# Decay matrix of a Mamba-2 (SSD) stage built from transposed sums and float32r products, and loads at the entries of two other stages reordered

## The edit

The cumulated sums of dA were spread over the partitions by eight fp32 products a tile (the column of dA, broadcast, times the triangle), which stood between the projection's groups 0 and 1; VectorE subtracted each row's own sum and added the mask, and ScalarE took one exponential of the whole. Now one fp32 product gives the sums transposed, with the eight heads on partitions 0 to 7 and again on 32 to 39; ScalarE copies them out rounded to float32r and VectorE replaces the second set by what the rounding left. Behind the projection's group 1 two float32r products put the mask into PSUM and eight more, with a 0/1 column as weights, add a head's sums to it. ScalarE takes eight exponentials from PSUM with the negated sum as bias. Its copies of xs and b_tok stand behind them.

Four of the loads of h tiles move from the start of the q/k/v projection to the end of the SSD branch, into memory that the SSD weights held. In the output projection the loads of modulation rows, of zeros and of the first expert's weights stand behind the loads of the first mix and x tiles, the weights a quarter at each of steps 1, 3, 5 and 7, and the second half of w_out is rounded and split a step later.

```diff
...
         lf = sb("lf", [P, H])
-        dt, dA = sb("dt", [P, H]), sb("dA", [P, H])
+        dt, dA = sb("dt", [P, H]), sb("dA", [P, 64])
+        pick, acT, neg_ac = sb("pick", [64, H], F32R), sb("acT", [64, P], F32R), sb("neg_ac", [P, H])
+        ident_r, mask_r = sb("a_ident_r", [P, P], F32R), sb("a_mask_r", [P, P], F32R)
         e_in, e_out = sb("e_in", [P, 3 * H]), sb("e_out", [P, 3 * H])
...
+        ac_done, ac_rounded, ac_split, neg_ac_ready, masks_ready = map(sem, ("ac_done", "ac_rounded", "ac_split", "neg_ac_ready", "masks_ready"))
+        p_ac = p_y[0:64, 256:384]
...
             step(LAST, nxt=False)
+            sp.wait_ge(proj_done, 3 * NT)
+            sp.wait_ge(h_stored, 32 * 8)
+            for pair, tile in ((0, 0), (1, 2)):
+                qkv_weights.load_h(sp, c, pair, tile, qh_loaded)
             sp.wait_ge(zx_ready, 3 * LAST + 3)
...
                 if back:
-                    pe.wait_ge(seg_ready, i)
+                    pe.wait_ge(decay_ready, i)
                 for k in range(KD):
...
                     pe.wait_ge(st_ready, i)
-                    pe.matmul(p_s[:, 0:H], c.tri[:], dA[:], start=True, stop=True)
-                    pe.matmul(p_s[:, H:2 * H], c.ones[:], dA[:], start=True, stop=True)
+                    pe.matmul(p_ac, dA[:], c.tri[:], start=True, stop=True).then_inc(ac_done, 1)
+                    pe.matmul(p_s[:, 0:H], c.tri[:], dA[:, 0:H], start=True, stop=True)
+                    pe.matmul(p_s[:, H:2 * H], c.ones[:], dA[:, 0:H], start=True, stop=True)
                     pe.transpose(p_lft, lf[:], c.ident[:]).then_inc(s_done, 1)
-
-                    pe.wait_ge(conv_first, i)
-                    for hh in range(H):
-                        last = pe.matmul(p_h[:, hh * P:(hh + 1) * P], dA[:, hh:hh + 1].to_broadcast([P, P]), c.tri[:],
-                                         start=True, stop=True)
-                    last.then_inc(at_done, 1)
                 if front:
                     project(i, 1, back)
                 if back:
+                    pe.wait_ge(conv_first, i)
+                    pe.wait_ge(masks_ready, 1)
+                    pe.wait_ge(ac_split, i)
+                    for b in range(2):
+                        four = slice(b * 512, b * 512 + 512)
+                        pe.matmul(p_h[:, four].rearrange("p (h t) -> p h t", t=P), ident_r[:], mask_r[:].unsqueeze(1).to_broadcast([P, 4, P]), start=True, stop=False)
+                        for hh in range(4 * b, 4 * b + 4):
+                            last = pe.matmul(p_h[:, hh * P:(hh + 1) * P], pick[:, hh:hh + 1].to_broadcast([64, P]), acT[:], start=False, stop=hh % 4 == 3)
+                    last.then_inc(at_done, 1)
 
...
                 if back:
+                    act.wait_ge(ac_done, i)
+                    act.activation(acT[:], p_ac, ACT.Copy).then_inc(ac_rounded, 1)
+                    act.wait_ge(ein_ready, i)
+                    act.activation(e_out[:], e_in[:], ACT.Exp).then_inc(e_ready, 1)
+                    act.wait_ge(neg_ac_ready, i)
+                    act.wait_ge(at_done, i)
+                    if not (isinstance(i, int) and i == 1):
+                        act.wait_ge(m_ready, i - 1)
+                    for hh in range(H):
+                        last = act.activation(seg[:, hh, :], p_h[:, hh * P:(hh + 1) * P], ACT.Exp, bias=neg_ac[:, hh:hh + 1])
+                    last.then_inc(decay_ready, 1)
                     act.wait_ge(xs_T, i)
                     act.activation(xs[:], p_xs[:], ACT.Copy).then_inc(xs_ready, 1)
                     act.wait_ge(btok_T, i)
                     act.activation(b_tok[:], p_y[:, 0:P], ACT.Copy).then_inc(btok_ready, 1)
-                    act.wait_ge(ein_ready, i)
-                    act.activation(e_out[:], e_in[:], ACT.Exp).then_inc(e_ready, 1)
-                    act.wait_ge(seg_ready, i)
-                    act.activation(seg[:], seg[:], ACT.Exp).then_inc(decay_ready, 1)
                 if front:
...
                     dve.tensor_tensor(e_in[:, 2 * H:], e_in[:, H:2 * H], e_in[:, 0:H], ALU.subtract).then_inc(ein_ready, 1)
-                    dve.wait_ge(at_done, i)
-                    for hh in range(H):
-                        last = dve.scalar_tensor_tensor(out=seg[:, hh, :], in0=p_h[:, hh * P:(hh + 1) * P], scalar=e_in[:, hh:hh + 1],
-                                                        in1=c.neg_ts[:], op0=ALU.subtract, op1=ALU.add)
-                    last.then_inc(seg_ready, 1)
+                    if not (isinstance(i, int) and i == 1):
+                        dve.wait_ge(decay_ready, i - 1)
+                    dve.tensor_scalar(neg_ac[:], e_in[:, 0:H], -1.0, None, ALU.mult).then_inc(neg_ac_ready, 1)
+                    dve.wait_ge(ac_rounded, i)
+                    dve.tensor_tensor(acT[32:64, :], p_ac[32:64, :], acT[32:64, :].bitcast(F32), ALU.subtract).then_inc(ac_split, 1)
                 if nxt:
...
                     dve.wait_ge(decay_ready, i)
+                    dve.wait_ge(btok_ready, i)
                     for g in range(2):
...
                     dve.tensor_copy(dt[rows, :], t(0)[rows, 0:H])
-                    dve.tensor_tensor(dA[rows, :], t(0)[rows, 0:H], c.neg_a[rows, :], ALU.mult).then_inc(dt_ready, 1)
+                    dve.tensor_tensor(dA[rows, 0:H], t(0)[rows, 0:H], c.neg_a[rows, :], ALU.mult)
+                    dve.tensor_tensor(dA[rows, 32:32 + H], t(0)[rows, 0:H], c.neg_a[rows, :], ALU.mult).then_inc(dt_ready, 1)
                 if nxt:
...
             dve.memset(state[:], 0.0).then_inc(st_ready, 1)
+            dve.memset(dA[:], 0.0)
+            dve.tensor_tensor(pick[:], c.ident[0:64, 0:H], c.ident[0:64, 32:32 + H], ALU.add)
+            dve.tensor_copy(ident_r[:], c.ident[:])
+            dve.tensor_copy(mask_r[:], c.neg_ts[:]).then_inc(masks_ready, 1)
             dve.sem_inc(y_ready, 1)
...
         self.raw_early, self.lo_early = self.overlay(nc, ctx, "early", EARLY)
+        with nc.sbuf_tensor("b_h_hi", [P, 3, 2, KD, P], F32R) as self.h_hi, nc.sbuf_tensor("b_h_lo", [P, 3, 2, KD, P], F32R) as self.h_lo:
+            pass
 
...
         sb = lambda n, s: ctx.enter_context(nc.sbuf_tensor(n, s, F32R))
+        self.h_place = ctx.enter_context(nc.sbuf_tensor("b_h_place", [P, 2, 3, 2, KD, P], F32))
         self.hi = sb("wb_hi", [P, KD, WB])
         self.raw_late, self.lo_late = self.overlay(nc, ctx, "late", KD - EARLY)
-        self.h_hi, self.h_lo = sb("b_h_hi", [P, 3, 2, KD, P]), sb("b_h_lo", [P, 3, 2, KD, P])
 
...
         refill[last] = (pair, tile, count)
-    arrived = {(0, 0): 1, (0, 1): 1, (1, 2): 1, (1, 0): 2, (2, 1): 2, (2, 2): 2, (3, 0): 3, (3, 1): 3, (4, 2): 3}
+    arrived = {(0, 0): 0, (0, 1): 0, (1, 2): 1, (1, 0): 1, (2, 1): 1, (2, 2): 2, (3, 0): 2, (3, 1): 2, (4, 2): 3}
     sums = [(0, SEQ), (TP, TK), (SEQ, TP)]
...
         def _(sp):
-            weights.load_h(sp, c, 0, 0, h_loaded[0])
-            weights.load_h(sp, c, 1, 2, h_loaded[1])
             for k in range(EARLY, KD):
...
                 for pair in pairs:
-                    if (n, pair) not in seen:
+                    if arrived[n, pair] and (n, pair) not in seen:
                         pe.wait_ge(h_loaded[pair], 32 * arrived[n, pair])
...
 
+        EARLY_AT = (1, 3, 5, 7)
         LASTB = len(Router.BATCHES) - 1
...
                     load_x(t + 1, 1 - s)
+                if t == -1:
+                    for g in range(2):
+                        for r, m in enumerate((M_G1, M_SC2, M_SH2)):
+                            sp.dma_start(rows[:, g, r, :], mod_row(c, g, m)).then_inc(small_loaded, 16)
+                if t == 0:
+                    sp.wait_ge(iotas, 1)
+                    sp.dma_start(c.slot_tok.rearrange("(p b) o -> p (b o)", p=P), empty[:].rearrange("p b o -> p (b o)")).then_inc(zeroed, 16)
+                    sp.dma_start(c.x2[TP:, :].rearrange("p (j d) -> p j d", d=P), c.zeros[:].unsqueeze(1).to_broadcast([P, KD, P])).then_inc(spare_zeroed, 16)
+                if t in EARLY_AT:
+                    weights.load_early(sp, EARLY_AT.index(t), early_loaded)
                 if is_tile(t - 1):
...
             load_mix(0)
-            for g in range(2):
-                for r, m in enumerate((M_G1, M_SC2, M_SH2)):
-                    sp.dma_start(rows[:, g, r, :], mod_row(c, g, m)).then_inc(small_loaded, 16)
-            weights.load_early(sp, early_loaded)
-            sp.wait_ge(iotas, 1)
-            sp.dma_start(c.slot_tok.rearrange("(p b) o -> p (b o)", p=P), empty[:].rearrange("p b o -> p (b o)")).then_inc(zeroed, 16)
-            sp.dma_start(c.x2[TP:, :].rearrange("p (j d) -> p j d", d=P), c.zeros[:].unsqueeze(1).to_broadcast([P, KD, P])).then_inc(spare_zeroed, 16)
             steps(step)(sp)
...
                     act.activation(lgT[:], p_l[:, 0:P], ACT.Copy).then_inc(lg_out, 1)
-                if isinstance(t, int) and t == -2:
-                    for half in range(2):
+                if t in (-2, -1):
```

(21 more changed lines are left out.)

## The program it belongs to

```python
SEQ, D_MODEL, H_SSD, DEC_SEQ = 2048, 1024, 8, 64
def ssd_scan(x, dA, Bm, Cm, h0):
    ...
    a_cum = jnp.cumsum(dA, axis=2)
    causal = jnp.tril(jnp.ones((CHUNK, CHUNK), bool))[:, :, None, None]
    seg = a_cum[:, :, :, None] - a_cum[:, :, None, :]
    decay = jnp.exp(jnp.where(causal, seg, -jnp.inf))
    cb = jnp.einsum('bctgn,bcsgn->bctsg', Cm, Bm)
    y_diag = jnp.einsum('bctsg,bctsgh,bcsghp->bctghp', cb, decay, x)
    ...
def mixer(h, ...):
    proj = h @ w_in
    ...
    y, h_fin = ssd_scan(xs * dt[..., None], dt * A, Bm, Cm, h0)
    ...
    out = jnp.concatenate([y_ssd, y_att], axis=-1).astype(h.dtype) @ w_out
```

## The kernel as it stood

| | |
|---|---|
| time, median of 3 runs | 2593.56 us (2591.78 to 2595.85) |
| the profiled execution's own time | 2597.99 us |
| its span in the trace | 2595.8 us |
| TensorE busy with matmuls | 2268.0 us, 87% of the span |
| VectorE busy | 1375.3 us, 53% |
| ScalarE busy | 982.5 us, 38% |
| GpSimd busy | 718.1 us, 28% |
| mean granted TensorE clock | 0.931 of full speed |

### Its profile

How to read it: one execution, slowest core, us unless ns; L and a number is a source line. 1 busy time by engine, 2 the same in 40 slices (tenths; PEclk the granted TensorE clock), 3 DMA queues, 4 the chain that set the end, 5 groups by cost and what they waited for, 6 DMA issues and landing times. The chain is left out here.

```text
span 2595.8 us, 35213 instructions
## 1 busy us (share of the span) xinstructions
PE 2268.0 (87%) x11464; PEld 1761.5 (68%) x11465; DVE 1375.3 (53%) x2801; ACT 982.5 (38%) x1730; POOL 718.1 (28%) x753
## 2 busy tenths in 40 slices
PE   2899999589999699999994999559999999999850
PEld 1899998467778455555553877448888888888640
DVE  2588888621010366666653677643446552435646
ACT  2566665311111145555553444122224431223423
POOL 0001111000000457777771011222223332223220
PEclk8999999699999699999996999779999999999885
DMA  6422221377752745544405544165577783657667
GB/s 223 163 84 85 73 77 66 147 234 250 273 196 107 169 112 107 106 100 89 89 9 187 163 134 143 63 219 149 150 225 245 246 283 84 192 146 218 224 189 275
DMA packets 191521, 408.39 MB, mean 157 GB/s; under 512 B 66458, under 2 KB 73928, under 8 KB 188000
## 3 DMA queue, kind: packets, MB, share of 16 engines
q1 hardware_dynamic: 162128, 304.44, 36.7%
q0 software_dynamic: 26672, 93.99, 13.4%
q10 hardware_dynamic: 2624, 8.72, 0.9%
HBM read 296.57 MB, written 110.53 MB: 157 GB/s over the span
## 5 line engine op out<-in xcount | busy, mean ns | idle before, releaser
L1383 POOL TENSOR_TENSOR c_acc<-c_acc,c_pr 128x512 f32<-128x512 f32 (+3 forms) x320 | 340.1, 1063 | 76.0 <-ACT c_pr L1505 35.3
L1505 ACT ACTIVATE c_pr<-c_ps,neg_f 128x512 f32<-128x512 f32 (+2 forms) x360 | 207.8, 595 | 161.8 <-PE c_ps L1449 156.0
L1535 DVE TENSOR_REDUCE c_mx<-c_pm 128x1 f32<-128x512 f32 (+3 forms) x304 | 178.9, 613 | 57.1 <-PE c_pm L1405 39.7
L1405 PE MATMUL c_pm<-c_km,c_q 66*128 66x512 f32 (+1 forms) x336 | 144.9, 448 | 21.9 <-DMA c_km<-f_k 15.7
L258 PE MATMUL x_pg<-x_g_hi,x_x_hi 128*128 128x512 f32 x336 | 136.0, 405 | 26.1 <-DVE x_x_lo L2469 26.1
L258 PE MATMUL p_zx<-wa_hi,ah_hi 128*128 128x432 f32 x408 | 152.9, 375 | 3.6 <-DVE ah_lo L649 3.6
L1458 PE MATMUL c_po<-c_pr,c_vv 128*64 128x512 f32 (+3 forms) x720 | 151.4, 522 | 0.0
L258 PE MATMUL x_pd<-x_d_hi,x_m_hi 128*128 128x512 f32 x344 | 140.8, 409 | 9.4 <-DVE x_m_lo L2479 9.4
L259 PE MATMUL p_zx<-wa_lo,ah_hi 128*128 128x432 f32 x408 | 148.6, 364 | 0.0
L260 PE MATMUL p_zx<-wa_hi,ah_lo 128*128 128x432 f32 x408 | 148.1, 363 | 0.0
L616 POOL TENSOR_TENSOR yskip<-xs,params 128x512 f32<-128x512 f32 x17 | 25.9, 1524 | 423.8 <-ACT xs L549 423.8
(11 more groups left out here) (393 smaller groups left out, 5481.5 us busy)
## 6 DMA issues: line engine op xcount, KB each, us to landing
x_raw_g<-in_w_gate_dram SPq DMA_DIRECT2D x32, 1024.0 KB, 8.1
x_raw_u<-in_w_up_dram SPq DMA_DIRECT2D x32, 1024.0 KB, 9.1
x_raw_d<-in_w_down_dram SPq DMA_DIRECT2D x32, 1024.0 KB, 6.9
b_wa<-in_w_ada_dram POOLq DMA_DIRECT2D x16, 1024.0 KB, 8.1
c_k<-k_hi SPq DMA_DIRECT2D x14, 672.0 KB, 13.9
h_hi<-ah_hi SPq DMA_DIRECT2D x17, 512.0 KB, 2.6
h_lo<-ah_lo SPq DMA_DIRECT2D x17, 512.0 KB, 3.5
d_mix<-mix SPq DMA_DIRECT2D x17, 512.0 KB
```

The source lines that it names most:

```text
L1383: pool.tensor_tensor(acc[:, ci % 2, cols], acc[:, ci % 2, cols], pr[:, i % RING, cols], ALU.add).then_inc(acc_done, 1)
L1405: last = pe.matmul(p_m[x % 2][:, 0:w * P], q2[0:KR, s, u["tile"] * P:(u["tile"] + 1) * P], km[:, s, kc], start=True, stop=not masked)
L1505: act.activation(pr[:, n % RING, cols], p_s[n % NPS][:, cols], ACT.Exp, bias=c.neg_f[:, it["h"], it["key"]:it["key"] + 1]).then_inc(exp_do ...
L1535: dve.tensor_reduce(mx[:, u % 2, pc["slot"]:pc["slot"] + 1], src, AX.X, ALU.max).then_inc(mx_done, 1)
```

## Forecast, written ahead of the run

TensorE paces steady SSD tiles at 22.65 us; waiting on VectorE's and ScalarE's chain makes them 25.7 us. Fifteen tiles add 45 us, less 9 (QKV) and 15 (output projection): 21 us more, 2614 us, range 2586 to 2632.

## On the chip

The kernel now needs 2.3% more time.

The kernel with the change takes 2654.07 us (2652.15 to 2655.09, median of 4) against 2592.89 us before (now also the median of 4): a ratio of 1.0234 with a 95% interval of 1.0218 to 1.025. It is 61 us slower, where the forecast was 21 us.

A forecast was written before the change was run, and what follows sets the result against it.

The forecast's parts named there:

- The wait behind ScalarE: Steady SSD tile: new products wait for VectorE's steps, ScalarE's silu, table load and scale, then copy and split, until 399.76.
- The new products: SSD tile on TensorE: ten float32r products plus a transposed sum replace eight fp32 ones of 1.86 us; 1.9 us in the loop.
- The exponentials: SSD tile on ScalarE: eight exponentials from PSUM at about 0.37 us each may add half a microsecond.
- The step that failed: SSD tile's end: the stretch from xs transposes to next y keeps its earlier 10.6 us, making the tile 25.7 us.
- The forecast's fifteen tiles: SSD branch: fifteen steady tiles, each 3.0 us longer, give 45 us more.
- The q/k/v entry: Start of QKV stage: the 17.4 us wait for h tiles goes, eight 1.75 us weight splits pace unit 0; about 9 us saved.
- The output projection's entry: Output projection's second turn: its 21.9 us wait on a mix tile queued behind weights shrinks; about 15 us saved.

## Afterwards

### Why the direction was right and the size wrong

The main cause of the 61 us is an order on ScalarE. TensorE can build the decay matrix only when ScalarE has copied the transposed sums and VectorE has split them, and ScalarE's program has that copy behind the silu of the conv result, a table load of 1.28 us and the scale of the next tile. In each steady tile TensorE stood idle for 2.16 us there, and in the stretches from 2 to 7 us behind the wait its granted clock was 0.66, 0.50 and 0.81 (0.50 is 1.2 GHz). With the copy moved ahead of the silu and the split right behind the conv steps, and all the same work, the kernel took 2596.0 us instead of 2654.1.

The whole is accounted for by runs. With the loads reordered and the old decay matrix: 2576 us. With the new decay matrix and the copy moved ahead: 2596, so 20 us are left, of which the trace shows 18. The new work in the 13 steady tiles, 23.41 us each instead of 22.65, is 10. The last three tiles took 8 us more; in two of them TensorE still waited 4.09 and 3.85 us for the split, where it had waited 2.83 and 1.32 us for the conv result before the change. With the copy where the change has it, and TensorE kept at full clock by wide unused products: 2635, so the wait costs 39 us. As the change has it: 2654, so the lower clock costs 19 us. That is 78 us lost in the SSD branch, against 17 us won by the loads.

Point by point:

- **The wait behind ScalarE: right.** The forecast put the end of the split 13.19 us after the tile's first y product; it came after 13.16 us.
- **The new products: nearly right.** They were put at 1.9 us, as dear as the old ones, and took 2.04 us (400.85 to 402.89). Where nothing waits a tile takes 23.41 us instead of 22.65.
- **The exponentials: too high.** Eight of 128x128 took 2.18 us, not the 2.9 us that the conv steps (0.37 us each) suggested. The half microsecond a tile that they might have added did not come: with the copy moved ahead TensorE was busy through the whole steady tile.
- **The step that failed: "what before ran from the xs transposes at 398.60 to the next y at 409.22, 10.6 us".** The forecast added a wait to the tile and took over the stretch behind it at the clock it had before. Behind the wait it took 11.99 us; it took 10.65 us with the copy moved ahead, and 10.66 us with the wait left in and full clock held by wide unused products. So a tile became 27.3 us, not 25.7. The forecast's fifteen tiles cost 70 us, not 45; that fifteen times 4.66 us comes to the same is luck in part, as only 13 of them are steady and the two behind them took 6.5 and 2.8 us more.
- **The SSD branch's last tile was left out of the sum.** Its last interval from y to y took 28.68 us instead of 23.15, and in it TensorE waited 6.10 us for the split, with no projection to run beside it. That is 5.5 us more.
- **The q/k/v entry: the new limit was named, but the old time was not read.** The forecast named the weight splits as the new limit, and they are: unit 0 left 17.3 us after the stage's first load. But it had left after 20.3 us before. The last split ended 18.1 us after the first load then, and 16.3 us after it now (507.63 + 1.76 - 491.27 and 580.89 + 1.75 - 566.39). So loading the h tiles early saved 3 us, not 9. TensorE's 17.4 us of idle time was not the price of the load: 4.6 us of it lay ahead of the stage's first load, and for the rest the splits were the next limit close behind.
- **The output projection's entry: right.** 15 us were forecast, 13.5 came.

25 us in the loop, 5.5 in the last tile, 6 at the q/k/v entry and 1.5 at the output projection make 38 of the 40 us between forecast and result. The other 2 us are not placed; the four runs of the kernel lie 3 us apart.

On the clock: the Trainium skill (TensorE: Matmul & The Clock Gate, section "What's actually happening") says that a monitor sets TensorE's clock by how busy it has lately been, with two rates. The trace agrees on the rates, 1.00 and 0.50. Busy time as the profile counts it does not decide, though: with nineteen unused products of 80 columns in the wait, the clock fell in ten of 13 steady tiles, in some with 0.02 us of idle time, and the kernel was no faster (2654.2 us), while ten of 512 columns held it at 1.00 in all 13 (2634.9 us). Nor does the filler alone: with the narrow products three of the 13 tiles kept the clock, one of them with 0.19 us of idle time. Why one tile keeps the clock and its neighbour does not is open. So is which property of the wide products holds it; no run here tells columns from other differences, such as the PSUM bank that they write.

### What to carry to other kernels

Where work moves to a place that waits for another engine, follow that engine's program in order up to the result that is waited for: here a 0.25 us copy stood behind 2.5 us of work that it did not need. A new wait in a loop bound by TensorE costs its own length and can cost the clock of what stands behind it; here that was half as much again (19 us beside 39). Read the clock over several tiles, as one tile can keep it where its neighbour loses it. An early load is worth only what the next condition, here the weight splits, leaves of it, so compare when the first result leaves the stage, not when the load lands.

### What the runs showed of the hardware

- TensorE's granted clock fell to 0.50 behind a wait of 2.16 us in a loop that otherwise keeps it busy. With ten 80-column products in the wait (1.2 us) it fell in seven of 13 steady tiles, and with nineteen (2.2 us) in ten of 13, in some with 0.02 us of idle time. It stayed at 1.00 in all 13 with ten 512-column products (2.47 us).
- Eight exponentials of 128x128 out of PSUM with a bias per partition took 2.18 us, 0.27 us each; six conv steps of the same size with a scale and a bias per partition took 2.20 us, 0.37 us each.
